# Column sums of squares streamed over 128 columns of ones instead of one, in six of the norms of a diffusion trunk

## What was changed

In six norms, (2,1), (3,1), (4,0), (5,1), (6,0) and (6,1), each matmul of `column_sums` streams all 128 columns of `ones` and writes 128 equal columns of the bank, four blocks filling it. `norm_root` reads the first column of each block. The bank was reserved for the norm already. The order of the instructions on every engine, and all waits, are as before.

```diff
+        WIDE = ((2, 1), (3, 1), (4, 0), (5, 1), (6, 0), (6, 1))
+
+        def ssq_out(q, h):
+
+            bank = ps[:, ssq_bank(q, h)]
+            return bank if (q, h) in WIDE else bank[:, 4 * h:4 * h + 4]
+
...
             def column_sums(q, h, src, at, first, last):
 
+                out, w = ssq_out(q, h), P if (q, h) in WIDE else 1
                 for t in range(4):
-                    mm = pe.matmul(ps[:, ssq_bank(q, h), 4 * h + t:4 * h + t + 1], src[:, at + t * P:at + t * P + P],
-                                   ones[:, 0:1], start=first and t == 0, stop=last and t == 3)
+                    mm = pe.matmul(out[:, t * w:t * w + w], src[:, at + t * P:at + t * P + P],
+                                   ones[:, 0:w], start=first and t == 0, stop=last and t == 3)
                 if last:
                     mm.then_inc(ssq_done[h], 1)
...
             def norm_root(q, h):
                 act.wait_ge(ssq_done[h], q + 1)
-                A(rms[:, 4 * h:4 * h + 4], ps[:, ssq_bank(q, h), 4 * h:4 * h + 4], ACT.Sqrt, scale=1.0 / D,
+                sums = ssq_out(q, h)
+                if (q, h) in WIDE:
+                    sums = sums.rearrange("p (t c) -> p t c", t=4)[:, :, 0]
+                A(rms[:, 4 * h:4 * h + 4], sums, ACT.Sqrt, scale=1.0 / D,
                   bias=eps[:, 0:1]).then_inc(rms_made[h], 1)
```

## The computation

```python
def _rms_norm(x, g):
    xf = x.astype(jnp.float32)
    y = xf * lax.rsqrt(jnp.mean(xf * xf, axis=-1, keepdims=True) + EPS)
    return (y * g.astype(jnp.float32)).astype(x.dtype)
...
        h_lat = _modulate(_rms_norm(x, norm_pre_mix[i]), sh_m, sc_m)
...
        x = x + g_m * _rms_norm(y_lat, norm_post_mix[i])
...
        f_lat = _conv_ffn(_modulate(_rms_norm(x, norm_pre_ffn[i]), sh_f, sc_f),
                          ffn_w_up[i], ffn_conv_w[i], ffn_conv_b[i], ffn_w_down[i])
        x = x + g_f * _rms_norm(f_lat, norm_post_ffn[i])
```

## The kernel as it stood

| | |
|---|---|
| median of 3 runs | 1996.49 us (1995.33 to 1996.8) |
| the profiled execution | 1994.68 us |
| its span, first to last instruction | 1993.0 us |
| TensorE busy | 1951.6 us (98%), 8814 matmuls |
| VectorE, GpSimd, ScalarE busy | 1668.7 (84%), 1281.5 (64%), 990.9 us (50%) |
| mean granted TensorE clock over the span | 0.982 |

### One profiled run, no edit

The page is one execution under the profiler, slowest core; times in us unless marked ns, Lnnn a source line. Parts: engine busy times, 40 slices in busy tenths (PEclk is TensorE's granted clock), DMA queues, the critical chain, the costliest instruction groups (busy, mean ns, idle before and its releaser), DMA issues. The chain is left out here.

```text
span 1993.0 us, 28008 instructions
## 1 busy us (share of the span) xinstructions
PE 1951.6 (98%) x8814; PEld 1590.4 (80%) x8814; DVE 1668.7 (84%) x1764; ACT 990.9 (50%) x1419; POOL 1281.5 (64%) x856
## 2 busy tenths in 40 slices
PE   7999999999999999999999999999999999999997
PEld 3777777788888888888888789878888888888885
DVE  5588888978789889999988877697889888888888
ACT  5867768456544444444444546473343334333333
POOL 3544234575877788888778984365676655656765
PEclk9999999999999999999999989799999999999998
DMA  8322322540222222222222331111111111111114
GB/s 328 103 88 84 120 84 85 201 170 32 89 87 89 95 95 94 85 84 89 90 95 92 117 119 54 53 53 54 63 53 53 53 53 63 53 53 63 53 53 169
DMA packets 78016, 179.74 MB, mean 90 GB/s; under 512 B 5104, under 2 KB 28944, under 8 KB 77328
## 3 DMA queue, kind: packets, MB, share of 16 engines
q1 hardware_dynamic: 77968, 179.13, 25.8%
HBM read 166.52 MB, written 12.58 MB: 90 GB/s over the span
## 5 line engine op out<-in xcount | busy, mean ns | idle before, releaser
L2253 POOL TENSOR_TENSOR So_lo<-So_raw,So_hi 128x512 fp32r<-128x512 f32 x120 | 201.1, 1682 | 199.3 <-DVE So_raw L2887 168.2
L2951 DVE TENSOR_TENSOR Y<-Y,ps 128x1024 f32<-128x1024 f32 x280 | 324.2, 1208 | 3.2
L1783 ACT ACTIVATE So_hi<-So_raw 128x512 fp32r<-128x512 f32 x180 | 112.4, 625 | 150.4 <-POOL So_raw L2245 77.6
L2024 POOL TENSOR_TENSOR red<-red,E_quad 128x512 f32<-128x512 f32 x77 | 124.9, 1623 | 60.4 <-ACT E_quad L1837 57.5
L1783 ACT ACTIVATE WB_hi<-rawB 128x512 fp32r<-128x512 f32 x120 | 74.6, 629 | 166.0 <-PE ps L1214 111.8
L1977 POOL TENSOR_TENSOR WA_lo<-rawA,WA_hi 128x1024 fp32r<-128x1024 f32 x20 | 57.9, 2895 | 148.6 <-DVE u L2588 107.9
L1783 ACT ACTIVATE WA_hi<-rawA 128x512 fp32r<-128x512 f32 x120 | 73.1, 625 | 119.1 <-PE ps L1234 83.3
L1214 PE MATMUL ps<-T_hi,So_hi 128*128 128x512 f32 x336 | 131.3, 391 | 0.0
L1214 PE MATMUL ps<-T_hi,So_lo 128*128 128x512 f32 x336 | 130.8, 389 | 0.0
L1214 PE MATMUL ps<-H_lo,WA_hi 128*128 128x512 f32 x336 | 130.7, 389 | 0.0
L1214 PE MATMUL ps<-H_hi,WA_lo 128*128 128x512 f32 x336 | 130.7, 389 | 0.0
(11 more groups left out here) (442 smaller groups left out, 6329.7 us busy)
## 6 DMA issues: line engine op xcount, KB each, us to landing
rawA<-wA SPq DMA_DIRECT2D x62, 512.0 KB, 3.2
rawB<-wB SPq DMA_DIRECT2D x62, 512.0 KB, 3.2
E_quad<-ada SPq DMA_DIRECT2D x44, 512.0 KB, 3.4
quad<-ada SPq DMA_DIRECT2D x8, 2048.0 KB, 9.5
rawB<-wC SPq DMA_DIRECT2D x22, 512.0 KB, 3.7
rawA<-wC SPq DMA_DIRECT2D x20, 512.0 KB, 3.6
ada_first<-ada SPq DMA_DIRECT2D x8, 1024.0 KB, 14.9
outT<-X SPq DMA_DIRECT2D x16, 512.0 KB, 3.0
```

Of the source, the lines that this page charges most:

```text
L1783: A(dst[:, at:at + HF], op_source(name), ACT.Copy).then_inc(op_hi, 1)
L2024: TT(red[:], red[:], E_quad[:, :, k % 2 * P:k % 2 * P + P], ALU.add).then_inc(red_made, 1)
L2253: TT(lo[:, at:at + HF], op_source(name), hi[:, at:at + HF].bitcast(F32), ALU.subtract)\
L2951: TT(at, at, ps[:, bank:bank + 2, :], ALU.add).then_inc(d_added, 1)
```

## A guess before measuring

TensorE, busy for 98% of the span, was taken as the bound, with 41.3 us at 1.2 GHz around norms. Gains 1.33 + 1.82 + 3.33 + 6.09 + 4.67 = 17.24 us gave 1979.3 us from 1996.49; range 1975.5 to 1986.

## On the chip

The edit saved 0.78% of the run time.

The changed kernel takes 1981.47 us in the median of 6 runs (1979.58 to 1982.13), the kernel before 1996.94 us in the median of its 6 (1995.33 to 1998.42): 15.5 us or 0.8% less, ratio 0.9922 with a 95% interval from 0.9911 to 0.9933. 1979.3 had been forecast, with a range from 1975.5 to 1986.0.

What follows compares the result with a forecast made beforehand.

Steps and rivals of the forecast that it cites:

- The price of a wide pass: In the sums, 200 passes stream 128 columns instead of one; taken as nothing, between nothing and 0.108 us each.
- (2,1), (3,1) and (6,1): At these norms, full clock on the work behind the narrow sums wins 1.33, 1.82 and 4.67 us.
- covers that had been named: Behind the spreads of norms (2,1) and (6,1), a longer wait for the first filled tile takes the remaining low-clock gain.
- (4,0): At this norm, sums win 1.14 us and the z passes behind them 2.19, together 3.33 us.
- the next 64 z passes take 13.80: Behind the sums of norm (4,0), z passes at full clock take 13.80 us instead of 15.99, winning 2.19.
- (6,0) and (5,1): Sums of (6,0) win nothing; from its spread through 24 products 9.96 us instead of 16.05, 6.09 won.
- the first rival: Clock falls in the wait behind (6,0) or at narrow (7,1), 1.7 us each: 1981.0 or 1982.7; chance 0.25.
- signs of being wrong: Wide pass clearly above 0.112 us, clock still falling behind wide sums, or stages keeping their length with TensorE idle.
- the rival's second place: At the program's end, 24 one-column sums of (7,1) let the clock fall, costing 1.7 us; both places together 1982.7.
- the likeliest case: Whole kernel: the forecast itself, all six norms' gains of 17.24 us and free streams, 1979.3 us; chance 0.58.
- rivals of dearer passes: At the wide sums, streams come partly on top, 1986 us, chance 0.05; or nothing overlaps, some 2015, chance 0.05.
- a change without effect: At the six norms, the clock follows something other than streamed columns and stays low: 1996.5 us; chance 0.07.

Runs made afterwards that it cites:

- The late: Against the kernel before, only norms (5,1), (6,0) and (6,1) made wide, the other norms left narrow: 1987.56 us, ratio 0.9956.
- the early three: Against the kernel before, only norms (2,1), (3,1) and (4,0) made wide, the other norms left narrow: 1989.48 us, ratio 0.9966.

## Afterwards

### Why the prediction was right, and where it was off

- **The cause.** The low clock behind one-column sums was the loss, and 128 columns take it away: 1.00 at (2,1), (3,1), (4,0) and (6,1), and all but 3.4 us around (6,0) and (5,1). The late and the early three each win their own part, and the norms that stay narrow keep 0.74 and 0.72. This is shown. Widths between 1 and 128 columns were not run.
- **The price of a wide pass**, taken as nothing: 40 passes take 4.54 us where 4.48 had been put, 32 take 3.49 wide and narrow, and 24 take 1163.73 - 1161.05 = 2.68 wide where they took 1163.75 - 1161.15 = 2.60 narrow. That is at most 0.08 us a norm: right. The 31 ns a pass that the prediction estimated from the Trainium skill's "TensorE: Matmul & The Clock Gate", section "Back-to-back issue gap", do not show here, where every pass brings its own f32 load; by that estimate 32 passes would have taken 1.0 us more.
- **(2,1), (3,1) and (6,1):** 1.45, 1.67 and 4.79 us against 1.33, 1.82 and 4.67. Right in the sums. Of the covers that had been named, that at (2,1) is there: the wait for the first filled tile is 0.46 us against 0.28 in the earlier trace rows. At (6,1) the wait did not grow as forecast; it was 0.47 us in the kernel before and is 0.46: from 1287.45 on the products behind that spread were at full clock already (0.23 us from start to start), so there was little low time left to cover.
- **(4,0):** 2.41 instead of 3.33 us. The step that failed is "the next 64 z passes take 13.80": 0.58 us of it became a wait for VectorE, the low halves of z tile 0, which the sum had not looked at. TensorE came sooner, but VectorE's reciprocal of (4,0) stood at 1177.89 where it had stood at 1178.07, behind VectorE's scaling and adding for (3,1); VectorE is busy for 19.61 of the 20 us from 1164 to 1184. From the kernel before and the changed one:

```profile
1178.07 0.17 DVE L2400 RECIPROCAL rstd<-rms 128x4 f32<-128x4 f32 x1
```

```profile
1177.89 0.17 DVE L2411 RECIPROCAL rstd<-rms 128x4 f32<-128x4 f32 x1
```

VectorE had begun that scaling 1.08 us sooner (1167.24 against 1168.32), but three of its additions there took 1.67 us and not two, the others about 0.7; why was not followed.
- **(6,0) and (5,1):** 4.40 instead of 6.09 us. That the sums of (6,0) win nothing was right (wait 2.30 us, 2.5 forecast). The rest is the first rival, given 0.25: the clock fell in that wait and cost 1.6 us, 1.7 forecast. From spread to spread it took 11.65 us, not 10.0, and one of the signs of being wrong, a fall behind wide sums, is met at this one place. Where the clock did not fall the stretch is 16.14 us, 5.99 won, and the forecast's 6.09 holds. The prediction set against this rival that the trace showed no bare wait of 2.5 us among dense work. The same trace shows one of 1.91 us among 512-column products, with the clock low behind it, which had not been looked at:

```profile
350.88 0.50 PE L789 MATMUL ps<-H_hi,WB_hi 128*128 128x512 f32 x1 [1.91 <-POOL WB_lo L1977]
...
348.00:356.00 8.00, 6.09 (x20) 4.52 (x19) 7.93 (x4) 6.41 (x8) 6.30 (x2) 0.79 0.19 66
```

- **The end:** the rival's second place, (7,1), cost 1.0 us, not 1.7, in the profiled execution; the slow spread there was covered by VectorE.
- **The time.** 15.5 us won against 17.24: the likeliest case, 1979.3, was 2.2 us too fast. Of this 0.45 is the kernel before, whose median came out at 1996.94 where the forecast started from 1996.49. The rest fits VectorE's wait (0.6 to 0.9), a fall that comes in some executions only (0 or 1.6) and another at the end (0 to 1). The rivals of dearer passes and of a change without effect are refuted.

### What to carry to other kernels

TensorE can be busy for 98% of a span and still lose time at half its clock; read the granted clock by stretch, and what runs before each fall. Where each f32 matmul brought its own weights and streamed one column, streaming 128 columns cost at most 0.08 us a norm here and kept the clock up for what followed. Then look at what the faster engine waits for: a new wait of 2 us can bring the low clock back. Shortening it (four profiled executions), or filling it with work that nobody reads (two), went with a clock that stayed up each time.

### What was not expected of the hardware

Identical code with nearly identical waits loses its clock in one execution and not in another. Behind the 2.30 us wait at (6,0) it fell in one of three profiled executions with wide sums; at (3,0), around 1.2 us of waiting and 8 narrow passes, in three of eleven. A place that no edit touches says it more often: behind the bare wait of 1.86 to 1.92 us near 350 the clock fell in nine of all thirteen, and behind one of 1.7 us near 1137 in none. So one profile of such a gap shows a possible cost, not the cost. The times of most kernels spread over 2 to 5 us. The run with the gap shortened is the steadiest (1978.14 to 1978.75), but the three others with the same shortening spread over 2.0 to 2.9 us, so that may be chance.
